# Gate and up products of the second block's first feed-forward (b1) by seven block products, with the residual stream held in DRAM meanwhile

**Profile.** How to read it: one execution, slowest core, us unless ns; L and a number is a source line. 1 busy time by engine, 2 the same in 40 slices (tenths; PEclk the granted TensorE clock), 3 DMA queues, 4 the chain that set the end, 5 groups by cost and what they waited for, 6 DMA issues and landing times.

```text
span 3977.7 us, 52832 instructions
## 1 busy us (share of the span) xinstructions
PE 3770.8 (95%) x22131; PEld 3158.3 (79%) x22131; DVE 1779.5 (45%) x2788; ACT 1475.5 (37%) x2334; POOL 1261.2 (32%) x767
## 2 busy tenths in 40 slices
PE   7999988999999999998999999999999989999999
PEld 5877766889987678676888888888877777788888
DVE  4355566445356766765212321111367755422123
ACT  4223345334235433433422342211355537443223
POOL 2010015334342423425232421121434423343224
PEclk9999999999999999999999999999999999999999
DMA  5221123333342121123333422222322211242333
GB/s 184 75 81 33 43 96 125 98 101 106 100 130 66 38 59 48 39 63 127 112 106 101 143 60 63 64 64 64 101 90 64 64 44 41 69 141 80 96 95 112
DMA packets 466521, 336.70 MB, mean 85 GB/s; under 512 B 17786, under 2 KB 439660, under 8 KB 466284
## 3 DMA queue, kind: packets, MB, share of 16 engines
q1 hardware_dynamic: 465600, 333.06, 27.8%
q10 hardware_dynamic: 683, 0.26, 0.0%
HBM read 331.17 MB, written 2.10 MB: 84 GB/s over the span
## 4 chain that ended last, share of the span: by engine, by line
PE 78%; DVE 9%; ACT 5%; POOL 3%; DMA 3%; issue 2%; SPq 0%; ACTq 0%; POOLq 0%; DVEq 0%
PE PS L107 76%; DVE A L124 2%; PE PS L115 2%; ACT A L118 1%; DVE A L132 1%; ACT L118 1%; POOL TM L124 1%; POOL RWr L124 1%; DMA MW<-in_mod_w 1%; DMA MW<-in_w_ada 1%; ACT RWH L121 1%; DVE XT L124 1%; DVE SM L144 1%; DVE TM L132 1%; DVE RWr L124 1%
## 5 line engine op out<-in xcount | busy, mean ns | idle before, releaser
L124 POOL TENSOR_TENSOR RWr<-RW,RWH 128x1024 fp32r<-128x1024 f32 (+2 forms) x309 | 706.0, 2287 | 1895.4 <-ACT RWH L121 1891.9
L107 PE MATMUL PS<-HTH,RWH 128*128 128x512 f32 (+2 forms) x3088 | 1125.2, 364 | 24.8 <-DVE HTr L124 8.3
L107 PE MATMUL PS<-HTr,RWH 128*128 128x512 f32 (+2 forms) x3088 | 1092.7, 354 | 0.0
L107 PE MATMUL PS<-HTH,RWr 128*128 128x512 f32 (+2 forms) x3008 | 1066.0, 354 | 0.0
L107 PE MATMUL PS<-Ar,RWH 128*128 128x512 f32 (+2 forms) x3424 | 867.4, 344 | 23.6 <-DVE Ar L124 9.6
L107 PEld LDWEIGHTS PS<-HTH,RWH 128*128 128x128 f32 x3088 | 588.9, 191 | 127.8 <-issue 32.6
L107 PEld LDWEIGHTS PS<-Ar,RWH 128*128 128x128 f32 x3424 | 596.8, 192 | 115.6 <-issue 22.4
L107 PEld LDWEIGHTS PS<-HTr,RWH 128*128 128x128 f32 x3088 | 589.2, 191 | 76.3 <-issue 6.5
L107 PEld LDWEIGHTS PS<-HTH,RWr 128*128 128x128 f32 x3008 | 572.7, 190 | 76.3 <-issue 0.6
L121 ACT ACTIVATE RWH<-RW 128x1024 fp32r<-128x1024 f32 (+2 forms) x476 | 474.7, 1002 | 313.0 <-DMA RW<-in_ffn_w_out 140.1
L107 PE MATMUL PS<-Ar,RWr 128*128 128x512 f32 (+2 forms) x1712 | 582.9, 340 | 0.0
(11 more groups left out here) (209 smaller groups left out, 4118.3 us busy)
## 6 DMA issues: line engine op xcount, KB each, us to landing
RW<-in_ffn_w_in SPq DMA_DIRECT2D x176, 512.0 KB, 3.8
MW<-in_mod_w SPq DMA_DIRECT2D x83, 512.0 KB, 4.4
MW<-in_w_ada SPq DMA_DIRECT2D x72, 512.0 KB, 4.3
RW<-in_ffn_w_out SPq DMA_DIRECT2D x58, 512.0 KB, 3.8
RW<-in_ffn_w_out SPq DMA_DIRECT2D x72, 384.0 KB, 3.3
RW<-in_mix_w_in SPq DMA_DIRECT2D x41, 512.0 KB, 3.8
RW<-in_ssd_w_in SPq DMA_DIRECT2D x40, 512.0 KB, 3.9
RW<-in_ev_w_in SPq DMA_DIRECT2D x24, 512.0 KB, 3.8
```

The costliest lines, as they stand in the source:

```text
L107: return self._ins(self.real and self.real.matmul(o, l, r, start=start, stop=stop, skip_group_check=True))
L124: return self._ins(self.real and self.real.tensor_tensor(out=o, in0=i0, in1=i1, op=op))
```

**Timings so far.**

| what | value |
|---|---|
| median of 3 runs | 3983.11 us (3982.42 to 3987.03) |
| profiled execution, its own time | 3979.53 us |
| span of its profile | 3977.7 us |
| mean granted TensorE clock | 0.982 |
| PE busy | 3770.8 us (95%), 22131 matmuls |
| DVE, ACT, POOL busy | 1779.5 (45%), 1475.5 (37%), 1261.2 (32%) us |
| share of the chain of waits on PE | 78% |
| DMA of a 384 KB weight panel, issue to landing | 3.3 us (median) |
| DMA of a 512 KB weight panel, issue to landing | 3.8 us (median) |
| HBM written | 2.10 MB |
| b1, its stretch of the trace | about 2270 to 2890 us |
| f0, its stretch of the trace | about 600 to 1150 us |

**Computes.**

```
D_FF = 2816

def swiglu_2(h, w_in, w_out):
    gate, up = jnp.split(h @ w_in, 2, axis=-1)      # w_in: 1024 x 5632
    return (jax.nn.silu(gate) * up) @ w_out         # w_out: 2816 x 1024

def ada_post(z, y, g, gate, w):
    return z + w * gate * rmsnorm(y, g)

def second_block(...):
    ...
        h = ada_pre(x, norm_pre[l, 0], m[0], m[1])
        x = ada_post(x, swiglu_2(h, ffn1_w_in[l], ffn1_w_out[l]), norm_post[l, 0], m[2], 0.5)
        hc = ada_pre(xc, norm_pre[l, 0], mc[0], mc[1])
        xc = ada_post(xc, swiglu_2(hc, ffn1_w_in[l], ffn1_w_out[l]), norm_post[l, 0], mc[2], 0.5)
    ...
```

**Modification.** b1 becomes a `FastFfn` in place of an `Ffn`. `FastFfn` needs 4608 elements per partition of the big tile A for sums of activation blocks, where YA stood. So YA's part is taken by XT itself: its eight tiles (128 x 768 fp32, 384 KB each) are written to a DRAM tensor (`spill`) while the first chunks and the first downs run, ScalarE's first copy of each gathered output waits for the write, and after the last block product they are read back into A at 9216 (`back`). `Post` then adds the gathered output in XT to `back` and writes the sum to XT.

```diff
@@ class Gather
-    def __init__(self, k, key, YA):
+    def __init__(self, k, key, YA, free=None):
...
     def scalar(self, s, g, m, bank, parts):
         if g == 0:
             n = parts[-1][1]
+            if self.free:
+                s.wait_ge(f"{self.free}{m}", m)
             s.wait_ge("pe.lin", *bank)
             s.copy(self.YA[:, m, 0:n], self.k.banks.of(*bank)[:, 0:n]).then_inc("s.ya", self.key, m).frees(*bank)
@@ class FastFfn
+    def sync(self, y, step, *a):
+        if self.away is None:
+            return
+        k, (spill, back, seen) = self.k, self.away
+        if step == "sums":
+            for m in {0: (0, 1, 2), 1: (3, 4), 2: (5,), 3: (6,), 4: (7,)}.get(a[0], ()):
+                for c0 in seen:
+                    y.wait_ge("v.htf", self.key, c0, m)
+                y.dma(spill[:, m, :], k.XT[:, m, :]).then_inc(f"sp.out{m}", m, by=16)
+        elif step == "down" and a[0] == len(FAST) - 1 and a[2] is self.last[0]:
+            m = a[1]
+            y.wait_ge(f"sp.out{m}", m)
+            y.wait_ge("pe.ff", self.key, a[0], FAST[a[0]][1] - 1, "p4")
+            y.dma(back[:, m, :], spill[:, m, :]).then_inc(f"sp.in{m}", m, by=16)
@@ class Post
     def add(self, e, kk, c0, c1):
-        x = self.k.XT[:, kk, c0:c1]
+        x = (self.k.XT if self.x is None else self.x)[:, kk, c0:c1]
         e.wait_ge("v.yn", self.gen, c0, kk)
-        e.tt(x, x, self.Y[:, kk, c0:c1], ALU.add).then_inc("g.xt" if kk % 2 else "v.xt", self.gen, c0, kk)
+        if self.x is not None:
+            e.wait_ge(f"sp.in{kk}", kk)
+        e.tt(self.k.XT[:, kk, c0:c1], x, self.Y[:, kk, c0:c1], ALU.add).then_inc("g.xt" if kk % 2 else "v.xt", self.gen, c0, kk)
@@ plan
-    tail, ffn = ffn.tail(), Ffn(k, "b1", a["ffn1_w_in_2"][0], a["ffn1_w_out_2"][0], PX, Gather(k, "b1", YA))
+    back = k.A[:, 9216:15360].rearrange("p (m t) -> p m t", t=NT)
+    tail, ffn = ffn.tail(), FastFfn(k, "b1", a["ffn1_w_in_2"][0], a["ffn1_w_out_2"][0], PX, Gather(k, "b1", k.XT, "sp.out"),
+                                    (k.spill, back, (512, 0, 256)))
...
-    post, pre = Post(k, "p0", 0, PX, YA, 0.5, gathered("b1")), Pre(k, "mix2", 1, PX, post_came("p0"))
+    post, pre = Post(k, "p0", 0, PX, k.XT, 0.5, gathered("b1", 4), back), Pre(k, "mix2", 1, PX, post_came("p0"))
```

More of the change, by code:

```diff
@@ L1041 @@
 class Gather:
-    def __init__(self, k, key, YA):
-        self.k, self.key, self.YA = k, key, YA
+    def __init__(self, k, key, YA, free=None):
+        self.k, self.key, self.YA, self.free = k, key, YA, free
     def vector(self, v, g, m, bank, parts, before):
@@ L1147, with __init__ @@
 class FastFfn(Ffn):
-    def __init__(self, k, key, w_in, w_out, parts, done):
+    def __init__(self, k, key, w_in, w_out, parts, done, away=None):
         super().__init__(k, key, w_in, w_out, parts, done, FAST)
+        self.away = away
         self.half, self.nums = self.n // 2, {}
@@ L2854, with __init__ @@
 class Post(Stage):
-    def __init__(self, k, gen, j, parts, Y, wgt, came):
+    def __init__(self, k, gen, j, parts, Y, wgt, came, x=None):
         self.k, self.gen, self.j, self.parts, self.Y, self.wgt, self.came = k, gen, j, parts, Y, wgt, came
+        self.x = x
     def vector(self, v, step, *a):
@@ L3957, in added, with gathered @@
         return lambda e, part, kk: e.wait_ge("v.xt", key, g, kk, part[0])
-    def gathered(key):
-        return lambda e, part, kk: e.wait_ge("v.ya", key, 2, kk, part[0])
+    def gathered(key, g):
+        return lambda e, part, kk: e.wait_ge("v.ya", key, g, kk, part[0])
     def entered(e, part, kk):
@@ L4047, in plan @@
     order += [(x, "gain", 0) for x in (post, pre)] + post_then_head(merge.tail(HX), post, pre, ffn_head(ffn, HX), pads(8, 168)) + [("mod_end", 168)]
-    post = Post(k, "p2", 2, HX, YA, 0.5, gathered("b2"))
+    post = Post(k, "p2", 2, HX, YA, 0.5, gathered("b2", 2))
     result = Result(k, out, post_came("p2"))
@@ L4188, in program @@
         k.a, k.con, k.gens, k.early = a, con, {}, []
+        k.spill = nc.dram_tensor("spill", (128, 8, NT), F).ap()
         k.XT = sb("XT", [128, 8, NT])
```

**Outcome.** About level: a run takes 0.35% less time than it did.

The changed kernel takes 3965.7 us (median of 6 runs, 3957.57 to 3971.39) against 3982.77 us before: ratio 0.9965, 95% interval 0.9952 to 0.9978. That is faster by 17 us by the medians and 14 us by the ratio, about half of the 31 us forecast. The profiled execution took 3957.57 us and is the fastest of the six; the granted clock of the others was 0.978 to 0.980, its own 0.982, so its total flatters the change.

The account below looks back on a forecast made before the run. The prediction took TensorE to bound b1: 3983 us, less 40 for fewer matmuls, plus 5 at b1's start, 3 at group ends and 1 for the spill, gives 3952 us, range 3941 to 3967.

Parts of the forecast that it names:

- its two terms for losses: In b1: 5 us because the first group's downs wait for the last hidden part, and together 3 us at group ends.
- That TensorE bounds b1: In b1, TensorE is busy all 50 us of each window, so shortening its work shortens the whole until another engine limits.
- 12 of 96 matmuls fewer in 20 chunks save 40 us: In 20 of b1's 22 chunks, a chunk falls from 16.55 to 14.56 us, saving 40 us.
- 5 us of losses at the start of b1: In b1's two-chunk first group, downs wait for the last hidden part: 5 us, after 4.4 us in f0.
- 3 us at the group ends: At b1's group ends, about a microsecond lost at each as in f0, together 3 us.
- shouldn't bind: In b1, VectorE, ScalarE and GpSimd can carry the block sums; f0 has them at 18 of 50 us on VectorE.
- 1 us for the spill: At b1's first downs, ScalarE's copies wait for the eight tile writes and weight panels queue behind them: 1 us.
- the reload hidden: In b1's tail, the reload starts 33 us before its adds need it and should be hidden.
- the writes run during the first downs: In b1, the spill writes eight tiles of 384 KB during some 20 us of the first downs.
- the way to end slower: SyncE holds weight panels back; TensorE's waits and lower clock cost over 50 us: about 3995 us; slower by over 0.2%, 0.03.

**Why the prediction was wrong.**

The prediction had the direction and the saving in TensorE's work right: 3952 us (3941 to 3967) and faster with 0.92. What failed are its two terms for losses, 5 us at the start of b1 and 3 us at its group ends, which measured about 11 and 13 us. The median, 3965.7 us, lies just inside the range, which is wide, but a gain of 31 us was forecast and 17 us came. In what follows b1's body is its stretch from the first whole up product to the last group's down products.

- **That TensorE bounds b1, and that 12 of 96 matmuls fewer in 20 chunks save 40 us.** Right. The trace after has 240 matmuls fewer, and a chunk by block products takes 14.7 us where nothing disturbs it, against 16.7 us: 40 us for 20.
- **5 us of losses at the start of b1, because the downs of two chunks wait for the last hidden part.** Mis-sized: about 11 us. The number came from one row on the waits of TensorE in the first block's feed-forward (f0), a wait of 4.4 us for that part. The same trace showed more that wasn't added up, in f0's start (window, length, PE, PEld, DVE, ACT, POOL busy, PEclk, DMA share, GB/s):

```profile
650.00:700.00 50.00, 42.18 (x230) 35.35 (x230) 36.17 (x31) 24.66 (x32) 33.34 (x12) 0.93 0.28 84
```

TensorE was busy for 42.18 of 50 us at a granted clock of 0.93. What the term left out is the work that VectorE and GpSimd do to build the block sums, during which they slow each other (a low part of 128x1536 took VectorE 5.0 us beside GpSimd's, and 1.7 us with GpSimd idle), and the matmuls at the lower clock behind each gap (4.8 us). With four plain chunks in b1's first group in place of two, b1's body fell from 468.0 to 463.2 us although two chunks went back to the slower form, which costs 4 us: the start's losses fell by 9 us.
- **3 us at the group ends, about one each, as in f0.** Mis-sized: about 13 us. f0 was no fair sample. It has modulation rows between its products, and by the panels' running numbers VectorE split the first down panel in three of its four groups, while in b1 GpSimd does it in three of four (2.94 us in two of them, ahead of the block sums that TensorE needs next). In the one group of f0 in which GpSimd did it too, TensorE did not wait for the block sums, so the modulation rows count as well; how much each of the two is worth in f0 no run shows. With the first two panels' splits exchanged between the two engines, and nothing else, b1's body fell from 468.0 to 461.9 us. Most of what is left is TensorE waiting 0.7 to 0.8 us for ScalarE's copies in the last chunk of a group, where no next chunk's product stands between, and f0 has these waits as well (2.7 us for four). No run took them away.
- **That VectorE, ScalarE and GpSimd "shouldn't bind", since f0 carries the same load.** Right inside a group (50.00 of 50 us busy from 2450 to 2500 us), wrong at the seams: a mean load of 20 to 28 of 50 us says nothing of a chain in which each step waits for the one before.
- **1 us for the spill, and the reload hidden.** Right within the noise. Without the spill b1's body was 466.7 us against 468.0, and the time 3963.2 against 3965.3 us. That the writes run during the first downs was wrong: they were all issued ahead of them. What was feared as the way to end slower, weight panels held back by SyncE, didn't come: in b1's body TensorE waited for no DMA.

So the main cause of the outcome: TensorE's work fell by 40 us; 24.5 us of that came back inside b1 as waits at its start and at its group ends and as matmuls at the lower clock behind them, so that b1's body fell by 15.6 us (483.8 to 468.2), and the kernel by 17 us. Of the 24.5 us the two edits together recover 15 (9 at the start, 6 at the ends); the kernel with both (a first group of four chunks, and the first two panels' splits exchanged) has a body of 457.2 us and takes 3957.6 us, ratio 0.9946 with an interval of 0.9928 to 0.9964. By the bodies the two causes are clear; in the total time no variant differs from the changed kernel by more than the intervals.

What stays open: whether the parts behind b1 really get a few us longer in the variants with a shorter body (1171 to 1174 us from the tail's start in four of them, 1164 to 1168 in the others). The part ahead of b1, with identical instructions, varied by 14 us, so this can be chance. Open too are the 9 us of the 24.5 that neither edit recovers.

**What to carry to other kernels.**

When a faster form of a product replaces a slower one, its gain per unit is read from steady windows, but its losses stand at the seams: read the earlier use of the same form seam by seam, by the distance of matmul starts and the granted clock, not by its waits view alone. A rotation of work over engines by a running number makes a copy of a stage behave otherwise than its model; check which engine gets the work that stands ahead of a critical chain. And a short first group is a poor place to hide the preparation of the next: making it longer gave back about 9 us, more than the 4 us that the two chunks' faster form was worth.

**What the hardware showed that was not expected.**

In these traces VectorE and GpSimd slow each other when both run instructions with two inputs in SBUF. A split of 128x1536 takes VectorE 1.7 us while GpSimd is idle, and 5.0 us while GpSimd does one of the same size, which takes 5.0 us as well; three sums of that size, with VectorE idle for most of the time, took GpSimd 10.4 us, 3.5 us each. A sum of that size took 1.75 us with GpSimd idle and 2.83 us beside GpSimd's sums of 128x512, which went from 1.3 to 2.7 us. The times look like those of two engines taking turns, one whole instruction each: 1.7 and 3.5 us make 5.2. The Trainium skill, page "SBUF — State Buffer", section "SBUF: two separate sides", says the same of these two engines: the port pair that they share is "an **exclusive lock**, not a bandwidth split", taken for a whole instruction, and an instruction of VectorE with two SBUF inputs counts among those that take it, against one of GpSimd that reads SBUF. These traces agree, by the 1.7 and 5.0 us above.

TensorE's granted clock was 1.00 up to a gap of 2.5 us, and then 0.51 for 6.7 us, in which there was one more gap of 0.8 us; behind a gap of 2.7 us it was 0.56 for 3.7 us. The matmuls in these stretches took 3.0 and 1.8 us more than at full pace, so each gap cost clearly more than its own length. In the kernel in which VectorE alone split the block sums, the gap ahead of the first block product was 1.8 us and the clock in the 3.6 us behind it 1.00; in the one with a first group of four chunks the longest wait was 1.3 us and the clock 1.00 over the whole body.
